# Loads, memory map and step order around the merge stage of a hybrid encoder layer

## What was changed

The merge tiles `oT` and `wout` change places in SBUF, the ring of x rows gets a fifth buffer and that of `h2` loses one. `oT` for tiles 0 and 1, five gate loads and the merge weights are issued from other steps of attention; the merge weights go by ScalarE's queue. The x rows' first loads and the divisions of attention B (`bout`) are placed at other steps. The four quarters of `w_up` are issued at merge steps 41, 49, 57 and 60, three quarters of `w_down` once the last merge product is read, and the first x4 loads at later MLP steps. ScalarE's relu gains two waits, for `h2` and for the store of the fifth x buffer.

```diff
--- before.py
+++ after.py
@@ -47,8 +47,8 @@
 RV = 3
 NQM = 4
 NG = 5
-NXR = 4
-NH2 = 4
+NXR = 5
+NH2 = 3
 
 W_HALVES = ("qa", "kb0")
 
@@ -352,16 +352,16 @@
         WOt = place("WOt", [128, 4, 128], BF16, 206)
 
         wbr = ring("wbr", 3, [128, 4, D], BF16, 2, 8)
-        wout = ring("wout", 2, [128, 4, D], BF16, 26, 8)
-        oT = ring("oT", 2, [128, 12, TT], BF16, 42, 12)
+        wout = ring("wout", 2, [128, 4, D], BF16, 50, 8)
+        oT = ring("oT", 2, [128, 12, TT], BF16, 26, 12)
         gr = ring("gr", NG, [128, 3, TT], BF16, 66, 3)
         zT = [place("zT0", [128, 8, TT], BF16, 198), place("zT1", [128, 8, TT], BF16, 81)]
         st3 = place("st3", [128, 3, 32], F32, 89)
         tb = ring("tb", 6, [128, TT], F32, 154, 2)
-        xr = ring("xr", NXR, [128, D], F32, 166, 4)
+        xr = ring("xr", 4, [128, D], F32, 166, 4) + [place("xr4", [128, D], F32, 194)]
         gml = place("gml", [128, D], F32, 182)
         h2 = ring("h2_", NH2, [128, D], BF16, 186, 2)
-        sqj3 = place("sqj3", [128, D], BF16, 194)
+        sqj3 = place("sqj3", [128, D], BF16, 192)
 
         wdn = place("wdn", [128, 32, D], BF16, 2)
         x4 = place("x4", [128, 4, D], F32, 66)
@@ -406,6 +406,7 @@
 
 
         fills, gates, gate_late, fill_no, merge_w = [], [], [], {}, {}
+        merge_o = {}
 
         def fill_v(f):
             _, g, t, s = f
@@ -424,9 +425,11 @@
                 put("mwload", f[1])
                 return
             if f[0] == "o":
-                put("oload", 0)
-                put("grow", 0)
-                put("grow", 1)
+                merge_o[f[1]] = len(fills)
+                put("oload", f[1])
+                if f[1] == 0:
+                    put("grow", 0)
+                    put("grow", 1)
                 return
             _, k, c, t = f
             fill_no[f] = len(fills)
@@ -598,21 +601,22 @@
             for k in (4, 5):
                 for c in range(4):
                     g_work.append(("g", k, c, t))
-                    if k == 4 and c == 2 and 1 <= t <= 5:
-                        g_work.append(("w", t - 1))
-            if t == 6:
-                g_work.append(("o",))
+                    if k == 4 and c == 2:
+                        extra = {1: ("w", 0), 2: ("w", 1), 3: ("w", 2), 5: ("o", 0), 6: ("o", 1), 7: ("w", 3)}
+                        if t in extra:
+                            g_work.append(extra[t])
         g_pump = Pump(g_work, len(b_steps) + 1)
         steps += b_steps
         attention_order(plan, b_steps, 2, ahead, g_pump, fill_g)
         for f in g_pump.rest():
             fill_g(f)
+        fill_g(("w", 4))
         while gate_late:
             put("gstore", gate_late.pop(0))
 
 
 
-        for m in (2, 3):
+        for m in (2, 3, 4):
             put("grow", m)
         n_m, n_rows = 8 * NTT, 4 * NTT
         made = [0]
@@ -620,26 +624,29 @@
         def merge_step():
             m = made[0]
             if m < n_m:
-                if m + 4 < n_m:
+                if m >= 1 and m + 4 < n_m:
                     put("grow", m + 4)
                 put("merge", m // 8, m % 8)
                 if m % 8 == 7 and m // 8 + 2 < NTT:
                     put("oload", m // 8 + 2)
-                if m % 8 == 7 and m // 8 in (3, 5):
-                    put("upload", m // 8 // 2 - 1)
+                if m in (41, 49, 57, 60):
+                    put("upload", (m - 41) // 8 if m < 60 else 3)
+                if m == n_m - 1:
+                    for i in range(3):
+                        put("dnload", i)
                 made[0] += 1
 
+        x_first = {3: 0, 5: 1, 7: 2, 8: 3, 9: 4}
+        b_spread = {2 + 4 * q4 + hh + q4: (q4, hh) for q4 in (1, 2, 3) for hh in range(4)}
+        b_spread = {j - 7: v for j, v in b_spread.items()}
         put("bln", 1, 0)
         put("rstore", 1, 0)
         for m in range(10):
             merge_step()
             if m == 0:
-                put("oload", 1)
                 put("rload", 1, 0)
-            if 1 <= m <= NXR:
-                put("xrow", m - 1)
-            if m == NXR + 1:
-                put("gload")
+            if m in x_first:
+                put("xrow", x_first[m])
             if m >= 6:
                 put("bout", 1, 0, m - 6)
             if m == 9:
@@ -647,31 +654,28 @@
                 put("rload", 1, 1)
         for j in range(n_rows):
             t, s = divmod(j, 4)
+            if j == 0:
+                put("gload")
             if j >= 1:
                 put("h2n", j - 1)
             put("wout", t, s)
             merge_step()
-            if j in (1, 3, 5):
-                put("bout", 1, (j + 1) // 2, 0)
-                put("bout", 1, (j + 1) // 2, 1)
+            if j in b_spread:
+                q4, hh = b_spread[j]
+                put("bout", 1, q4, hh)
+                if hh == 3:
+                    put("bstore", 1, q4)
+                    if q4 < 3:
+                        put("rload", 1, q4 + 1)
             put("ystore3", j)
             if j >= 1:
                 put("h2store", j - 1)
             merge_step()
-            if j >= 1 and j + 3 < n_rows:
-                put("xrow", j + 3)
-            if j in (1, 3, 5):
-                q4 = (j + 1) // 2
-                put("bout", 1, q4, 2)
-                put("bout", 1, q4, 3)
-                put("bstore", 1, q4)
-                if q4 < 3:
-                    put("rload", 1, q4 + 1)
+            if j >= 1 and j + NXR - 1 < n_rows:
+                put("xrow", j + NXR - 1)
             if j == 4 * NTT - 5:
                 put("hload", 0)
-        for i in (2, 3):
-            put("upload", i)
-        for i in range(4):
+        for i in (3,):
             put("dnload", i)
         for t in range(NTT):
             for c in range(32):
@@ -679,8 +683,8 @@
                 if t == 0 and c == 0:
                     put("h2n", n_rows - 1)
                     put("h2store", n_rows - 1)
-                    for s in range(4):
-                        put("x4load", 0, s)
+                if t == 0 and c in (8, 12, 16, 20):
+                    put("x4load", 0, c // 4 - 2)
                 if c == 3 and t + 1 < NTT:
                     put("hload", t + 1)
             for s in range(4):
@@ -1240,10 +1244,19 @@
                     q.wait_ge(s_ln3, j + 1)
                     act.activation(out=st3[:, 2, j:j + 1], in_=st3[:, 1, j:j + 1], func=AF.Exp,
                                    scale=-0.5).then_inc(s_rs3, 1)
+                elif kind == "mwload":
+                    i, = key
+                    dst, k, src = (wbr[i], i, WBR) if i < 3 else (wout[i - 3], i - 3, WOUT)
+                    q.wait_ge(s_late[1], 160)
+                    q.wait_ge(s_fill, merge_w[i])
+                    act.dma_start(out=dst[:], in_=src[512 * k:512 * (k + 1), :].rearrange("(kc p) n -> p kc n", p=128)
+                                  ).then_inc(s_mw[i], 16)
                 elif kind == "up":
                     t, c = key
                     n = 32 * t + c
                     q.wait_ge(s_sq3, n_rows)
+                    q.wait_ge(s_h2, n_rows - 2)
+                    q.wait_ge(s_y3[4], 16 * (n_rows // NXR))
                     q.wait_ge(s_upt, max(n - 1, 0))
                     q.wait_ge(s_up, n + 1)
                     act.activation(out=rl[n % 2][:], in_=bank[n % 3][:, :], func=AF.Relu).then_inc(s_relu, 1)
@@ -1535,17 +1548,13 @@
                     pool.dma_start(out=GT[t, dc, :, br, :], in_=gob[g % NGOB][:]).then_inc(s_gob[g % NGOB], 16)
                 elif kind == "dnload":
                     i, = key
-                    q.wait_ge(s_wa, 64)
+                    if i < 3:
+                        q.wait_ge(s_y, 3 * n_m)
+                    else:
+                        q.wait_ge(s_wa, 64)
                     pool.dma_start(out=wdn[:, 8 * i:8 * (i + 1), :],
                                    in_=w_dn_d[1024 * i:1024 * (i + 1), :].rearrange("(c p) n -> p c n", p=128)
                                    ).then_inc(s_wdn[i], 16)
-                elif kind == "mwload":
-                    i, = key
-                    dst, k, src = (wbr[i], i, WBR) if i < 3 else (wout[i - 3], i - 3, WOUT)
-                    q.wait_ge(s_late[1], 160)
-                    q.wait_ge(s_fill, merge_w[i])
-                    pool.dma_start(out=dst[:], in_=src[512 * k:512 * (k + 1), :].rearrange("(kc p) n -> p kc n", p=128)
-                                   ).then_inc(s_mw[i], 16)
                 elif kind == "merge":
                     t, dc = key
                     m = 8 * t + dc
@@ -1734,10 +1743,8 @@
                     sp.dma_start(out=OT[4 * S2 + q4, :, 4:8, :], in_=OTb[:]).then_inc(s_ob, 16)
                 elif kind == "oload":
                     t, = key
-                    if t == 0:
-                        q.wait_ge(s_fill, fill_no[("g", 5, 3, 6)] + 1)
-                    else:
-                        q.wait_ge(s_fill, len(fills))
+                    if t < 2:
```

(6 more changed lines are left out.)

## What the kernel has to compute

```python
def encoder_layer(x, mem, ...):
    h = rms_norm(x, g_mix)
    proj = h @ w_in
    qa, ka, va, qb, kb, vb, qm, gate_logits = jnp.split(proj, split_at, axis=-1)
    oa = banded_attention(...)      # window 128, 8 heads of 64, sink logit
    ob = dilated_attention(...)     # (window, dilation) = (128,1),(512,4),(2048,16), groups weighted by denominators
    om = memory_attention(...)      # 256 memory tokens
    branches = jnp.stack([oa, ob, om], axis=2).astype(x.dtype)        # (N, S, 3, 512)
    y_br = jnp.einsum('nsbc,bcd->nsbd', branches, w_branch)            # (N, S, 3, 1024)
    gates = jax.nn.sigmoid(gate_logits.reshape(n, s, N_BRANCH, D_MODEL) + b_gate)
    x = x + jnp.sum(gates * y_br, axis=2) @ w_out
    h2 = rms_norm(x, g_mlp)
    x = x + jnp.square(jax.nn.relu(h2 @ w_up)) @ w_down               # D_FF = 4096
    return x
```

## Where the time went without the edit

| | |
|---|---|
| Time, median of 3 runs | 2527.74 us (2522.11 to 2529.53) |
| Profiled execution, slowest core | 2528.2 us span, cores from 2506.1 us |
| TensorE busy | 2433.1 us, 96% |
| VectorE, ScalarE, GpSimd busy | 49%, 39%, 22% |
| DMA | 363.75 MB, mean 144 GB/s |
| Merge stage, 1480 to 1520 us | 188 matmuls in 40 us, clock 1.00, DMA share 1.00, 335 GB/s |
| MLP, 1760 to 1800 us | 187 matmuls in 40 us, clock 1.00, DMA share 0.06, 13 GB/s |

### Profiler output for the unedited kernel

The page is one execution under the profiler, slowest core; times in us unless marked ns, Lnnn a source line. Parts: engine busy times, 40 slices in busy tenths (PEclk is TensorE's granted clock), DMA queues, the critical chain, the costliest instruction groups (busy, mean ns, idle before and its releaser), DMA issues.

```text
span 2528.2 us, 43165 instructions; the slowest of 8 cores (2506.1 to 2528.2 us)
## 1 busy us (share of the span) xinstructions
PE 2433.1 (96%) x13936; PEld 1159.5 (46%) x13936; DVE 1244.5 (49%) x2087; ACT 978.6 (39%) x2120; POOL 547.5 (22%) x604
## 2 busy tenths in 40 slices
PE   6999999999999989999998999979999999999999
PEld 3554444444444445445543444434444444444444
DVE  3775666665564456555657888621222313122231
ACT  4665555557667645555540111210211202021120
POOL 3662051600000122323336666300000000000000
PEclk9999999999999999999998999989999999999999
DMA  7774567656776997898999999892020211302010
GB/s 177 181 193 98 126 129 151 149 131 112 134 129 156 213 194 163 178 240 203 220 215 301 315 312 322 210 198 84 9 76 26 59 51 34 84 9 75 26 43 34
DMA packets 377310, 363.75 MB, mean 144 GB/s; under 512 B 228548, under 2 KB 318916, under 8 KB 374244
## 3 DMA queue, kind: packets, MB, share of 16 engines
q1 hardware_dynamic: 340692, 288.10, 44.1%
q0 software_dynamic: 36400, 72.89, 15.9%
HBM read 222.43 MB, written 141.62 MB: 144 GB/s over the span
## 4 chain that ended last, share of the span: by engine, by line
PE 82%; DMA 6%; ACT 3%; SPq 3%; issue 3%; DVE 2%; POOL 0%; another core or an unknown queue 0%; ACTq 0%; DVEq 0%; POOLq 0%
PE p_b L1102 18%; PE p_b L1091 16%; PE p_b L1031 14%; PE p_b L1054 10%; PE p_b L1051 7%; PE p_b L1066 6%; PE p_b L908 4%; PE p_b L1078 4%; PE p_b L861 3%; DMA t_wup<-sWU 2%; DMA sGT<-t_gob 2%; SPq L1597 1%; DVE t_stb L1283 1%; DMA t_wt<-w_in 1%; SPq L1593 1%
## 5 line engine op out<-in xcount | busy, mean ns | idle before, releaser
L1031 PE MATMUL p_b<-t_wt,t_hT 128*128 128x512 bf16 x2048 | 450.1, 380 | 8.7 <-DMA t_wt<-w_in 8.7
L1091 PE MATMUL p_b<-t_h2Tt,t_wup 128*128 128x512 bf16 x2048 | 448.8, 382 | 7.5 <-DMA t_wup<-sWU 7.5
L1102 PE MATMUL p_b<-t_wdn,t_upT 128*128 128x512 bf16 x2048 | 446.0, 380 | 6.0 <-DMA t_wdn<-w_down 6.0
L1249 ACT ACTIVATE t_rl<-p_b 128x512 f32<-128x512 f32 x256 | 152.8, 597 | 695.3 <-PE p_b L1091 693.7
L1054 PE MATMUL p_b<-t_hT,t_wt 128*128 128x512 bf16 x1536 | 367.0, 385 | 8.0 <-ACT t_tgb L1216 8.0
L1091 PEld LDWEIGHTS p_b<-t_h2Tt,t_wup 128*128 128x128 bf16 x2048 | 201.5, 98 | 253.5 <-issue 15.3
L1446 DVE TENSOR_TENSOR t_upT<-t_rl 128x512 bf16<-128x512 f32 x256 | 177.2, 693 | 281.7 <-ACT t_rl L1249 281.7
L1102 PEld LDWEIGHTS p_b<-t_wdn,t_upT 128*128 128x128 bf16 x2048 | 201.0, 98 | 249.7 <-issue 9.5
L1031 PEld LDWEIGHTS p_b<-t_wt,t_hT 128*128 128x128 bf16 x2048 | 200.1, 98 | 245.4 <-issue 12.4
L1452 DVE TENSOR_TENSOR t_x<-p_b,t_x 128x512 f32<-128x512 f32 x64 | 44.3, 692 | 400.9 <-PE p_b L1102 400.9
L1283 DVE TENSOR_REDUCE t_stb<-t_sqb 128x4 f32<-128x512 f32 (+2 forms) x292 | 182.1, 636 | 74.7 <-ACT t_sqb L1136 68.9
(11 more groups left out here) (101 smaller groups left out, 2532.1 us busy)
## 6 DMA issues: line engine op xcount, KB each, us to landing
sGT<-t_gob POOLq DMA_DIRECT2D x192, 128.0 KB, 5.0
t_gr<-sGT SPq DMA_DIRECT2D x64, 384.0 KB, 10.7
t_xt<-x SPq DMA_DIRECT2D x32, 512.0 KB, 6.1
t_xr<-x SPq DMA_DIRECT2D x32, 512.0 KB, 10.4
y<-t_xr SPq DMA_DIRECT2D x32, 512.0 KB, 9.0
t_x<-y SPq DMA_DIRECT2D x32, 512.0 KB, 5.2
y<-t_x SPq DMA_DIRECT2D x32, 512.0 KB, 3.4
t_wt<-w_in POOLq DMA_DIRECT2D x15, 1024.0 KB, 14.7
```

The costliest lines, as they stand in the source:

```text
L1031: h = pe.matmul(bank[b][:, 0:n], lhsT=src[:, kc, 128 * u.s:128 * u.s + 128], rhs=w[:, kc, 0:n], start=kc == 0, stop=kc == 7)
L1091: h = pe.matmul(bank[b][:, :], lhsT=wup[:, kc, c * 128:(c + 1) * 128], rhs=h2Tt[t % 2][:, kc, :], start=kc == 0, stop=kc == 7)
L1102: h = pe.matmul(bank[b][:, :], lhsT=upT[:, c, s * 128:(s + 1) * 128], rhs=wdn[:, c, half * 512:(half + 1) * 512], start=c == 0, stop=c == 31)
L1249: act.activation(out=rl[n % 2][:], in_=bank[n % 3][:, :], func=AF.Relu).then_inc(s_relu, 1)
```

## A guess before measuring

The prediction took TensorE, busy 96% of the span, to bound the kernel, so only holes in its work could be won. It summed 10 + 16 - 3 = 23 us to 2505 us, with a range of 2492 to 2522.

## On the chip

New time over old: 1.0152, so slower.

The changed kernel takes 2565.24 us (median of 4 runs, 2562.18 to 2658.91) against 2528.14 us (median of 4 runs): the ratio is 1.0152 (95% interval 1.0132 to 1.0173), so it is slower by some 37 us.

A forecast was written before the change was run, and what follows sets the result against it.

The forecast's parts named there:

- 10 us won at the merge stage's start: Start of the merge stage: gate and oT loads before the denominators' store, divisions spread; about 10 of 16.4 us back.
- 16 us won from merge to MLP: Passage from merge to MLP: w_up and three quarters of w_down issued earlier; 16 of 24.5 us back.
- 3 us lost to more DMA traffic: End of attention and merge stage: 1.5 MB of oT and gate loads, 4 MB of w_up added; about 3 us lost.
- the delay of the transposed load: Start of MLP: early w_down transfers delay the first MLP tile's load; part of 8 us added, not sized alone.
- the strongest way to the other side: Merge and MLP: three delays keep 24.5 us of holes and add 8 us, giving 2536 us; chance of slower 0.06.
- a relu that waits for a store: In the MLP: the relu waits for output row 29's store to land; part of 8 us added, not sized alone.
- gates starved by w_up: In the merge stage: w_up transfers starve the gate loads; part of 8 us added, not sized alone.
- Two other feared costs: Merge and MLP: the relu waiting for a row store, and w_up starving gate loads; both within the 8 us added.

## Afterwards

### Why the prediction was wrong

The prediction was 2505 us, the time is 2565.24 us. It forecast 10 us won at the merge stage's start, 16 us won from merge to MLP, and 3 us lost to more DMA traffic.

**The main cause: w_down, issued early, holds the transposed load that the first up matmul needs.** In the changed kernel the load of the first MLP tile took 58.2 us to land (mean of the cores) against 9.2 us before, and TensorE stood still for 41.0 us between the last output row and the first up matmul, against 0.2 us. With the wait of w_down on the last row put back alone, the load took 11.2 us, the hole was 0.2 us and the time 2526.44 us against 2534.62 us for the kernel before on that chip. With half of w_down made early in the kernel before and nothing else changed, the hole was 45.0 us and the time 2554.64 and 2562.88 us, ratio 1.0093. Early w_down also held the stores of the last `h2` rows: VectorE waited 16.3 us for them (mean; none before, 2.3 us with w_down late), and the last 80 matmuls of the merge stage took 32.7 us, against 20.5 before and 22.1 with w_down late. In the kernel before with half of w_down early and its four `h2` buffers that wait was none and the 80 matmuls took 22.5 us, so the loss of the fourth buffer probably had its part; no run puts it back alone.

**The step that failed is the cost of early w_down, for which the sum had no term.** The prediction added up 10, 16 and -3 us, and the 3 us stood for oT, gates and w_up alone. It named the delay of the transposed load as the strongest way to the other side, but put it, together with a relu that waits for a store and gates starved by w_up, at 8 us, and worked that out from no row. Measured, the hole alone was 41.0 us and the last rows lost 12.2 us more. The reason shows in the packets: the two queues took turns by packet, and from 1630 to 1664 us 2643 packets of w_down moved 5.35 MB beside 2644 packets of the load that moved 0.68 MB. A load in packets of a quarter of a kilobyte, which landed in 8.7 us with no w_down beside it, thus waits while all of w_down passes. With 4 MB of w_down early and 4 MB held until the load had landed, the load took 34.8 us and the hole was 17.0 us. A sign could have been read before: in the kernel before, the second MLP tile's load took 28.0 us beside w_down, where the first took 8.7 us.

**The gain from merge to MLP was there, and a little larger than forecast.** From the first up matmul to the last matmul the kernel went from 905.7 to 886.1 us, 19.6 us less, where 16 were expected; no up or down matmul waited for its weights. Part of that is bought by the hole, during which weights land: half of w_down early in the kernel before, with w_up as late as ever, gave 886.4 us too. With w_down late again and no hole, 14.3 us of it stayed (891.4 us), with a wait of 4.3 us for w_down (mean). What is left in that kernel to bring it is w_up inside the merge stage, with the later x4 loads; the two were not separated. Starting w_down early adds about 5 us and costs 41 us.

**The gain at the merge's start came, and was lost ahead of it.** Ten us were expected from gates and oT loaded ahead of the denominators' store and from the spread divisions. The first 400 matmuls of the stage took 95.9 us against 104.3 before, 8.4 us less. But TensorE waited 10.5 us for the last value loads of attention, 3.6 before, and the merge stage started 8.8 us later. The prediction had this cost in its 3 us for traffic; it was mis-sized. With w_down late, putting back both oT loads and two gate loads brought that wait from 11.5 us to none and the start 12.6 us forward, at 5.2 us more in the merge stage: 2516.31 us against 2534.62 us for the kernel before, ratio 0.9944, where w_down late alone had 0.9966.

**What the spread divisions of attention B brought stays open.** No run puts them back where they were. VectorE met a division at the first output row whose denominators were requested one row earlier, and waited 9.5 us (mean; 0.8 before). Moved two rows on, with w_down late, that wait was gone, but the wait for the gain rows (a mean of 9.8 us) took its place, and the merge stage grew from 296.1 to 301.5 us.

**Two other feared costs were there, and small.** With w_down late the relu's new waits held TensorE for 0 to 3.0 us, by core. And w_up did slow the gates: in that kernel the 200 matmuls beside its last quarters took 47.1 us against 43.2 before, with VectorE waiting 5.0 us for gates there and 0.4 before. So without early w_down the merge stage took 296.1 us against 297.1 before: 6.9 us won in its first 400 matmuls, most of it lost again beside w_up and in the last rows.

### What to carry to other kernels

Before a large load is moved forward, look for the small-packet load (here a transposed one) that the next stage needs first, and let the large one wait for it: here 6 MB that started 12 us ahead of it, and 2 MB that followed, turned 9 us into 58 us. Compare packets, not bytes, when two queues share the DMA engines. Look at the stores too: a ring of buffers that was wide enough becomes a wait when its stores land later. Moving loads ahead into a stage whose own loads are just in time moves the wait there (8.4 us won, 8.8 us lost), and removing one engine's wait shows its worth only if the next load in its order is already there.

### What the runs showed of the hardware

- Two queues on the same DMA engines, w_down and the transposed load, advanced by equal packets, not equal bytes: 2643 against 2644 packets, 5.35 against 0.68 MB in the changed kernel, and 1131 against 1128 packets with half of w_down held back. While this lasted the full DMA engines (share 1.10) moved 161 GB/s, against 335 GB/s at share 1.00 in the merge stage before.
- The same transposed load took 9.2 us with no w_down beside it, 11.2 us in the changed kernel with w_down late, 34.8 us beside 4 MB of w_down and 58.2 us beside all of it. Beside early w_down it landed 0.5 to 2.4 us behind the last quarter in flight (slowest cores of three kernels). Its issue on the SyncE queue lasted 5.8 us without w_down and 49.4 us beside it, and the next `h2` store was issued only after it, at 1664.2 us.
- With w_down late the second tile's load also took 50.6 us on the slowest core, and no matmul waited for it, since the first tile's up and down matmuls ran meanwhile.
